# First transfers, statistics, angles and softmax division rearranged in a hybrid attention block on eight cores

### What does this kernel compute?

```python
h = rms_norm(x, attn_norm_g)
q_a, k_a, v_a, z_b, q_m = split(h @ w_in)          # 1024 -> 512, 128, 128, 512, 256
q_a, k_a = rope(q_a, positions), rope(k_a, positions)
o_a = swa_sink_attention(q_a, k_a, v_a, sinks)     # window of 128, softmax with a sink
u, v = split(gelu(z_b)); o_b = u * (w_s @ layer_norm(v) + b_s)
k_m, v_m = split(rms_norm(mem, mem_norm_g) @ w_mem_kv)
o_m = softmax(q_m @ k_m.T / 8) @ v_m               # 256 memory tokens, 4 heads
gates = sigmoid(h @ w_gate + b_gate)               # three gates of 1024
x = x + (gates_a * (o_a @ wb_a) + gates_b * (o_b @ wb_b) + gates_m * (o_m @ wb_m)) @ w_out
x = x + square(relu(rms_norm(x, ffn_norm_g) @ w_ff1)) @ w_ff2
return rms_norm(x, final_norm_g)
```

### What does the change do?

x and the first weights lie side by side in memory and come in four transfers, each with two 128-row blocks of x and their first weights, instead of nine pieces; the position row comes behind the first full strip. ScalarE squares two blocks at a time, and VectorE folds the squares in three halving additions before the products with ones. The angle arithmetic moves from VectorE to GpSimd, ahead of the swaps. ScalarE rather than VectorE takes the memory queries out of PSUM, their scale moving into the softmax. The attention, and with it the turning of the queries, comes two gates later. The division of the softmax goes from one VectorE operation to four on GpSimd.

```diff
@@ sync: loads
-            load_x(0)
-            load_first(0)
-            for j in range(1, FIRST):
-                load_x(j + 1)
-                load_first(j)
+            for j in range(FIRST):
+                part = slice(GAINS + j * PAIR if j else 0, GAINS + (j + 1) * PAIR)
+                sp.dma_start(XW[:, part], xw[:, part]).then_inc(first_loaded[j], 16)
+            load(4)
             sp.dma_start(POS[:], pos[0:1, :].partition_broadcast(P).squeeze(1)).then_inc(pos_loaded, 16)
-            load(4)
+            load(5)
...
@@ tensor
-            def token_stat(src, pitch, out, starts, name):
+            def token_stat(src, out, starts, name):
                 for j, t in enumerate(starts):
-                    for k in range(KC):
-                        last = pe.matmul(out[:, j:j + 1], src[:, k * pitch + t:k * pitch + t + P], ones[:, 0:1],
-                                         start=k == 0, stop=k == KC - 1)
+                    last = pe.matmul(out[:, j:j + 1], src[:, t:t + P], ones[:, 0:1], start=True, stop=True)
                 last.then_inc(name, 1)
...
-            pe.wait_ge(sig["x_squared"], KC)
-            token_stat(x_sq, TH, bank(5), WINDOWS, sig["x_stat"])
+            pe.wait_ge(sig["x_sum"], 3)
+            token_stat(x_sq, bank(5), WINDOWS, sig["x_stat"])
...
-                pe.wait_ge(sig["p_ready"], n + 1)
+                pe.wait_ge(sig["p_ready"], 4 * (n + 1))
...
-                    if g == 3 * n + 3:
+                    if g == 3 * n + 3 + ATTEND:
                         swa_turn(n)
...
-                    if g == 15 + 4 * t:
+                    if g == 15 + ATTEND + 4 * t:
                         mem_turn(t)
...
@@ scalar
             split_hi(4)
-            for k in range(3):
-                x_square(k)
+            split_hi(5)
+            for j in range(FIRST):
+                x_squares(j)
             for i in range(TOGETHER):
                 evict(i)
-            split_hi(5)
-            for k in range(3, KC):
-                x_square(k)
...
+            evict_qm(0)
             split_hi(16)
+            evict_qm(1)
...
@@ vector
             split_lo(4)
+            split_lo(5)
+            def fold(tile, width, steps, squared, name):
+                dve.wait_ge(squared, 4)
+                for i in range(steps):
+                    n = width >> (i + 1)
+                    if i:
+                        dve.wait_ge(name, i)
+                    dve.tensor_tensor(tile[:, 0:n], tile[:, 0:n], tile[:, n:2 * n], ALU.add).then_inc(name, 1)
+            fold(x_sq, KC * TH, 3, sig["x_squared"], sig["x_sum"])
...
-            dve.wait_ge(pos_loaded, 16)
-            dve.tensor_scalar(ang[:], POS[:], col(C_INVF), None, ALU.mult).then_inc(sig["angle_step"], 1)
...
-                if s in (Z_S, QM_S, QM_S + 1):
-                    turn_queries((Z_S, QM_S, QM_S + 1).index(s))
+                if s == QM_S:
+                    fold(mem_sq, KC * MEM, 3, sig["mem_squared"], sig["mem_sum"])
...
-                dve.tensor_tensor(p3, p3, st[:, ST_RDEN:ST_RDEN + 4].unsqueeze(2).to_broadcast([P, 4, width]), ALU.mult)\
-                    .then_inc(sig["p_ready"], 1)
...
                 gate_slot(g)
+                if g == 0:
+                    turn_queries(0)
+                    turn_queries(1)
+                if g == 1:
+                    turn_queries(2)
...
@@ gpsimd
+            pool.wait_ge(first_loaded[0], 16)
+            pool.wait_ge(pos_loaded, 16)
+            pool.tensor_scalar(ang[:], POS[:], col(C_INVF), None, ALU.mult).then_inc(sig["angle_step"], 1)
+            pool.wait_ge(sig["angle_step"], 1)
+            pool.tensor_scalar(turns[:], ang[:], 1.0 / 6.283185307179586, ROUND, ALU.mult, ALU.add)\
+                .then_inc(sig["angle_step"], 1)
+            pool.wait_ge(sig["angle_step"], 2)
+            pool.tensor_scalar(turns[:], turns[:], -ROUND, None, ALU.add).then_inc(sig["angle_step"], 1)
+            pool.wait_ge(sig["angle_step"], 3)
+            for j, part in enumerate(TWO_PI_PARTS):
+                pool.tensor_scalar(COS[:], turns[:], -part, None, ALU.mult).then_inc(sig["angle_step"], 1)
+                pool.wait_ge(sig["angle_step"], 4 + 2 * j)
+                pool.tensor_tensor(ang[:], ang[:], COS[:], ALU.add).then_inc(sig["angle_step"], 1)
+                pool.wait_ge(sig["angle_step"], 5 + 2 * j)
+            pool.tensor_scalar(ang[:], ang[:], 3.1415925, -3.1415925, ALU.min, ALU.max).then_inc(sig["angle"], 1)
             pool.wait_ge(sig["act_evicted"], 1)
             swap_halves(k_rot, k_raw, sig["k_swapped"])
             pool.wait_ge(sig["act_evicted"], 5)
             swap_halves(q_rot, q_raw, sig["q_swapped"])
             pool.wait_ge(sig["x_ms"], 1)
             power(st[:, ST_RSTD:ST_RSTD + 3], st[:, ST_MS:ST_MS + 3], 3, sig["x_rstd"])
...
+            def normalise(i, width):
+                pool.wait_ge(sig["rden_done"], i + 1)
+                for c in range(4):
+                    p = probs[i % 2][:, c * width:(c + 1) * width]
+                    pool.tensor_scalar(p, p, st[:, ST_RDEN + c:ST_RDEN + c + 1], None, ALU.mult).then_inc(sig["p_ready"], 1)
```

More of the change, by code:

```diff
@@ L39 @@
 MASKED = -1e31
-X_PARTS = (0, 1, 2, 4, 6, KC)
 WINDOWS = (0, HALO, TH - P)
 FIRST, TOGETHER = 4, 3
+PAIR = 2 * TH + 2 * TOGETHER * P
+ATTEND = 2
 Q_S, V_S, U_S, Z_S, QM_S = 4, 6, 7, 9, 11
@@ L55 @@
 RAW_SLOTS, W_SLOTS = 4, 4
-WARM = 5
+WARM = 6
 LO_AHEAD = W_SLOTS - 1
@@ L77, with build @@
 ST_X1_SUM, ST_R2, ST_Y_SUM = 56, 58, 60
+ST_QSCALE = 48 + 16
 TWO_PI_PARTS = (6.28125, 0.00193023681640625, 5.062669515609741e-06, 7.6936233e-09)
 ROUND = 12582912.0
-def build(nc, xT, memT, pos, first, weights, small, gfin, yT):
+def build(nc, xw, memT, pos, weights, small, gfin, yT):
     ctx = ExitStack()
@@ L116, in build @@
         gate_in = [sb(f"gate_in{j}", [P, T]) for j in range(2)]
-        st = sb("st", [P, 64])
+        st = sb("st", [P, 66])
         neg_sink = sb("neg_sink", [P, 4])
@@ L123, in bank @@
             return PS[:, 512 * i + o:512 * i + o + n]
-        X = XC[:, GAINS:GAINS + KC * TH]
-        col = lambda c, n=1: XC[:, c:c + n] if c < GAINS else C[:, c - GAINS:c - GAINS + n]
+        pairs = XW[:, GAINS:GAINS + FIRST * PAIR].rearrange("p (j c) -> p j c", c=PAIR)
+        col = lambda c, n=1: XW[:, c:c + n] if c < GAINS else C[:, c - GAINS:c - GAINS + n]
         ident, ones = col(C_IDENT, P), col(C_ONES, P)
         f32 = lambda ap: ap.bitcast(F32)
-        X3 = X.rearrange("p (k t) -> p k t", t=TH)
+        x_at = lambda k, t0=0: XW[:, GAINS + k // 2 * PAIR + k % 2 * TH + t0:GAINS + k // 2 * PAIR + (k % 2 + 1) * TH]
+        first_w = lambda j: pairs[:, j, 2 * TH:PAIR]
+        q_raw, q_rot, q_rope = (pairs[:, :, 2 * TH + j * T:2 * TH + (j + 1) * T] for j in range(3))
         G3 = G[:].rearrange("p (s t) -> p s t", t=T)
@@ L140, in build @@
         probs = [mem_x[:, j * 1024:(j + 1) * 1024] for j in range(2)]
-        relu = [q_raw[:, j * T:(j + 1) * T] for j in range(2)]
-        hid = [q_raw[:, (2 + j) * T:(3 + j) * T] for j in range(2)]
+        relu = [q_raw[:, j, :] for j in range(2)]
+        hid = [q_raw[:, 2 + j, :] for j in range(2)]
         warm = z_y[:, 0:T]
@@ L146, in build @@
         raw_loaded = [sem(f"raw_loaded{j}") for j in range(RAW_SLOTS)]
-        half_loaded = [sem(f"half_loaded{j}") for j in range(2)]
-        x_loaded = [sem(f"x_loaded{j}") for j in range(5)]
+        first_loaded = [sem(f"first_loaded{j}") for j in range(FIRST)]
         mem_loaded = [sem(f"mem_loaded{j}") for j in range(2)]
@@ L181, in load @@
             def load(s):
[L182 to L186, removed]
+                if s >= FIRST + RAW_SLOTS:
+                    sp.wait_ge(sig["w_lo"], s - RAW_SLOTS - HALVED + 1)
                 sp.dma_start(RAW[s % RAW_SLOTS][:], weights[s - FIRST, :, :]).then_inc(raw_loaded[s % RAW_SLOTS], 16)
             half = KC * MEM // 2
[L191 to L205, removed]
-            load_x(0)
-            load_first(0)
-            for j in range(1, FIRST):
-                load_x(j + 1)
-                load_first(j)
+            for j in range(FIRST):
+                part = slice(GAINS + j * PAIR if j else 0, GAINS + (j + 1) * PAIR)
+                sp.dma_start(XW[:, part], xw[:, part]).then_inc(first_loaded[j], 16)
+            load(4)
             sp.dma_start(POS[:], pos[0:1, :].partition_broadcast(P).squeeze(1)).then_inc(pos_loaded, 16)
-            load(4)
+            load(5)
             sp.dma_start(C[:, 0:C_BS - GAINS], small[:, 0:C_BS - GAINS]).then_inc(small_loaded, 16)
-            for s in range(5, 8):
+            for s in range(6, 8):
                 load(s)
@@ L317, in proj @@
             def proj(s):
-                if s > Q_S:
+                if s >= V_S:
                     bank_free(s)
                 at, width = (0, TH) if s == V_S else (HALO, T)
-                strip(s, bank(3 if s == Q_S else s % 2, width), H, TH, at, width)
```

(124 more changed lines are left out.)

108 lines of the change are left out of this document (58 added, 50 removed).

### What did one profiled run look like?

The page is one execution under the profiler, slowest core; times in us unless marked ns, Lnnn a source line. Parts: engine busy times, 40 slices in busy tenths (PEclk is TensorE's granted clock), DMA queues, the critical chain, the costliest instruction groups (busy, mean ns, idle before and its releaser), DMA issues.

```text
span 402.4 us, 6775 instructions; the slowest of 8 cores (395.3 to 402.4 us)
## 1 busy us (share of the span) xinstructions
PE 384.0 (95%) x2755; PEld 361.9 (90%) x2755; DVE 252.7 (63%) x358; ACT 209.0 (52%) x357; POOL 25.1 (6%) x37
## 2 busy tenths in 40 slices
PE   7789999999999999999899999999999999999990
PEld 5789999999999999999899998899889988999880
DVE  2582586587877865699875674376644774366534
ACT  4475472377666644444555584365444653456421
POOL 0022000000100000356000000000000000000000
PEclk9696898999999999999999999999999999999997
DMA  7899254435344354535673667644854567445303
GB/s 177 257 303 290 80 151 139 157 114 182 124 158 156 113 167 150 201 108 165 205 254 114 203 180 250 197 143 173 248 193 136 182 206 237 162 158 183 131 0 104
DMA packets 20078, 68.95 MB, mean 171 GB/s; under 512 B 2320, under 2 KB 3088, under 8 KB 20048
## 3 DMA queue, kind: packets, MB, share of 16 engines
q1 hardware_dynamic: 19728, 67.84, 52.0%
q0 software_dynamic: 320, 0.69, 0.6%
HBM read 66.78 MB, written 1.05 MB: 169 GB/s over the span
## 4 chain that ended last, share of the span: by engine, by line
issue 53%; PE 35%; DMA 4%; DVE 4%; POOL 2%; ACT 1%; SPq 0%; POOLq 0%; DVEq 0%
PE PS L241 9%; PE PS L242 8%; PE PS L243 8%; DMA RAW<-weights 3%; PE PS L293 3%; DMA XC<-xT 1%; PE PS L281 1%; PE PS L275 1%; PE PS L277 1%; PE PS L276 1%; POOL z_raw L1183 1%; DVE z_raw L1061 1%; POOL z_raw L1181 1%; DVE M_lo L1067 1%; DVE W_lo L784 1%
## 5 line engine op out<-in xcount | busy, mean ns | idle before, releaser
L784 DVE TENSOR_TENSOR W_lo<-RAW,W_hi 128x1024 fp32r<-128x1024 f32 (+1 forms) x120 | 149.1, 1245 | 42.1 <-ACT W_hi L550 38.9
L550 ACT ACTIVATE W_hi<-RAW 128x1024 fp32r<-128x1024 f32 (+1 forms) x120 | 125.8, 1049 | 90.0 <-PE PS L531 42.9
L241 PE MATMUL PS<-H_hi,W_hi 128*128 128x256 f32 (+1 forms) x504 | 145.8, 289 | 1.6 <-DVE W_lo L784 1.6
L242 PE MATMUL PS<-H_lo,W_hi 128*128 128x256 f32 (+1 forms) x504 | 144.0, 286 | 0.0
L243 PE MATMUL PS<-H_hi,W_lo 128*128 128x256 f32 (+1 forms) x504 | 144.0, 286 | 0.0
L241 PEld LDWEIGHTS PS<-H_hi,W_hi 128*128 128x128 f32 x504 | 97.7, 194 | 4.7 <-issue 4.1
L242 PEld LDWEIGHTS PS<-H_lo,W_hi 128*128 128x128 f32 x504 | 97.7, 194 | 0.1
L243 PEld LDWEIGHTS PS<-H_hi,W_lo 128*128 128x128 f32 x504 | 97.7, 194 | 0.0
L1096 DVE TENSOR_TENSOR q_raw<-q_raw 128x256 f32<-128x256 f32 x32 | 13.6, 425 | 35.9 <-ACT q_raw L751 35.9
L751 ACT ACTIVATE q_raw<-PS 128x256 f32<-128x256 f32 x32 | 12.3, 384 | 35.9 <-PE PS L243 35.6
L529 PE MATMUL PS<-W_hi,M_hi 128*128 128x512 f32 x64 | 25.0, 390 | 0.0
(11 more groups left out here) (170 smaller groups left out, 548.4 us busy)
## 6 DMA issues: line engine op xcount, KB each, us to landing
RAW<-weights SPq DMA_DIRECT2D x117, 512.0 KB, 3.9
RAW<-first SPq DMA_DIRECT2D x3, 384.0 KB, 9.1
mem_x<-memT SPq DMA_DIRECT2D x2, 512.0 KB, 7.5
yT<-G SPq DMA_DIRECT2D x4, 256.0 KB, 3.0
XC<-xT SPq DMA_DIRECT2D x3, 320.0 KB, 8.3
C<-small SPq DMA_DIRECT2D x1, 640.0 KB, 7.5
q_rot<-q_raw POOLq DMA_DIRECT2D x4, 128.0 KB, 6.5
mem_x<-gfin SPq DMA_DIRECT2D x1, 512.0 KB, 5.3
```

The source lines that it names most:

```text
L241: pe.matmul(out, wh, hi, start=start, stop=False, skip_group_check=shared)
L242: pe.matmul(out, wh, lo, start=False, stop=False, skip_group_check=shared)
L550: act.activation(W_hi[s % W_SLOTS][:, 0:n], RAW[s % RAW_SLOTS][:, 0:n], ACT.Copy).then_inc(sig["w_hi"], 1)
L784: dve.tensor_tensor(W_lo[s % W_SLOTS][:, 0:n], RAW[s % RAW_SLOTS][:, 0:n], f32(W_hi[s % W_SLOTS][:, 0:n]), ALU.subtract).then_inc(sig["w_l ...
```

### How fast was the old version?

| what | value |
|---|---|
| time, median of 3 runs | 404.21 us (403.49 to 405.56) |
| profiled execution, its time | 404.35 us |
| profiled execution, span of the slowest core | 402.4 us |
| TensorE (PE) busy | 384.0 us, 95% |
| VectorE (DVE) busy | 252.7 us, 63% |
| ScalarE (ACT) busy | 209.0 us, 52% |
| GpSimd (POOL) busy | 25.1 us, 6% |
| longest waits of PE for VectorE's low part: first strips (L311), later strips (L241) | 2.7 us, 1.6 us |

### What was expected?

TensorE, nearly always busy, was taken to bound the kernel. Terms 9.9 + 4.2 + 1.6 + 1.0 - 3.0 - 1.5 = 12.2 us saved gave 392 us; it predicted 392.5 us, range 387 to 399.

### What happened to the run time?

Slower: a run takes 4.4% more time than it did.

The changed kernel takes 421.9 us (median of 4 runs, 421.5 to 422.6) beside 404.0 us before: the ratio is 1.044, 95% interval 1.040 to 1.047. It is slower by 18 us, on the other side of the forecast of 392.5 us.

What follows compares the result with a forecast made beforehand.

Steps and rivals of the forecast that it cites:

- 1.5 us for the divisions: Attention steps: four GpSimd divisions have one strip, 2.9 us, before TensorE turns the result; 1.5 us of waiting for memory halves.
- 3 us given back ahead of the gates: Before the gates: GpSimd's in-order queue ends angles near 28 us, power near 33.5, while TensorE reaches the spread near 31.
- savings of 16.7 us: Ahead of the gates: 9.9 us from sums of squares, 4.2 clock, 1.6 query strip wait, 1.0 first strips.
- The product side: Sums of squares on TensorE: folding cuts 7.84 us for x and 3.47 for mem to 1.0 and 0.4, saving 9.9.
- the 1.6 us wait of a query strip: Before the gates: the strip waits for its low part, split only after the angles; moving them closes 1.6 us.
- 4.2 us for normal products: Before the gates: without long one-column stretches the halved clock goes, returning some 2.4 and 1.8 us.
- the strongest way to the other side: GpSimd twice as slow beside busy VectorE: spread waits 10 us, clock 3, six attention steps 2 each; near 407 us; slower 0.05.

### Why was the prediction wrong?

The change made the kernel slower, 404.0 to 421.9 us, because TensorE waits for the softmax division that moved to GpSimd. With that division alone added to the kernel before, the time rose by 15.6 us; with it alone put back on VectorE in the changed kernel, the time fell by 16 us to 405.7; and with GpSimd doing all its divisions but TensorE not waiting for them it fell to 407.1. The loss lies in the gate stage, the 24 strips of gate weights with the attention worked in between them, which grew from 81.3 to 101.0 us (median of the eight cores): 9.9 us are waits for the divisions, 2.6 us a wait for queries that are now turned late, and the rest is nearly all the halved clock behind these waits, estimated at 7.2 us from the granted clock.

**The step that failed: 1.5 us for the divisions.** The prediction gave the four divisions of an attention step the time of one strip, 2.9 us, before TensorE transposes the result, counted 1.5 us of waiting for the two memory halves, and booked nothing for the four steps of the window attention and nothing for the clock behind a wait. Measured were 7.2 us and 2.8 us, and with the clock the gate stage lost 16.2 us to the divisions (its median with the division on GpSimd less that with it on VectorE), so some 6 us to the clock. Three things were mis-sized. TensorE was idle already 2.1 us after GpSimd began. A division of 256 columns took GpSimd 0.92 us where VectorE split no weights, so four need 3.7 us by themselves, where VectorE had needed 1.22 us for all four together. And a division that met VectorE's split of a weight strip took 1.8 to 2.2 us; two of every four did, which made 5.5 to 5.8 us. By these rows some 3 us of the 7.2 would have come without VectorE's work, and 4 us came of it (an estimate). The one price of GpSimd arithmetic on a tile that the prediction names is an addition of 256 columns that took 0.74 us, the shortest of its kind in the trace; the same line also had entries of 1.6 us. VectorE was busy for 31.0 of the 40 us from 80 to 120 us before the change, so company was to be expected.

**The next step that failed: 3 us given back ahead of the gates.** Of savings of 16.7 us the prediction kept 13.7 there; 0.8 came on the slowest core, and 2.2 by the median of the cores. The product side was right: the sums of squares fell from 7.84 to 1.30 us for x and from 3.47 to 1.01 for mem, the 1.6 us wait of a query strip closed, and TensorE began the strip behind them, v, 7.6 us sooner (slowest core of each kernel). But the angles took 14.7 us on GpSimd, from 19.9 to 34.6 us (forecast: 17 to 28). They began late because the position row, now sent behind the first full strip, landed only then, and they ran slower than forecast. The two swaps took 4.5 us more, and x's statistic stood behind them: TensorE waited 4.1 us for it on the slowest core and 5.0 to 8.6 us on the others, in place of 3. The prediction also left out that the products with a column of ones, which add up the squares, wait for VectorE's folds, 2.3 and 1.9 us. With the angles back on VectorE, where they took 3.6 us, the time fell from 403.3 to 396.7.

**The clock did not come back.** The prediction booked 4.2 us for normal products that would no longer run at the halved clock. It put the halving down to the one-column products alone; but in the changed kernel TensorE waited just before those products and before the statistic was spread to all partitions, and the granted clock was 0.50 behind these waits all the same, from 30 to 34 us, from 42 to 46 us and from 64 to 68 us. Between 20 us and the gates the lowered clock cost an estimated 5.2 us before the change and 5.1 after it, as medians of the cores. No run separates a wait from the short products behind it; behind the divisions stand no one-column products, and the clock fell there too. It is not the same each time: behind the same wait of 1.9 us for the fold, the mean clock between 62 and 80 us was 0.81 on the slowest core of the changed kernel and 1.00 on that of the kernel with the division back on VectorE.

**What it did not see:** the queries are now turned in the first two gates, and the first scores waited 2.6 us for them; with the turning put back ahead of the gates, in the kernel with the division on VectorE, 2.4 us went.

**What was right:** TensorE bounds the kernel and what its queue loses arrives at the end: from the last gate on, every core took 238.3 to 240.1 us before the change and after it. And the strongest way to the other side, GpSimd twice as slow beside a busy VectorE with long waits behind it, is in the main what happened. It was priced at 407 us, but its own terms come to about 412 us: 404.2 less the savings of 16.7, plus 10 for the spread, 3 for the clock and six times 2 for the attention. In hindsight a chance of 0.05 for the slower side was too little, since that way needed only that VectorE be busy, which the profile showed.

Of the change, the wide transfers, the folded squares, the memory queries on ScalarE and the later attention together are worth 1.9% (396.7 us against 404.1 in the same series). The gain lies ahead of the gates, which begin at 71.5 us in place of 79.2 (medians of the cores). These four were not taken apart.

### What carries over to other kernels?

Work taken from a busy engine to an idle one must be priced in the new engine's company, and against its deadline: count from the moment the input is there to the moment the bound engine wants the output, here 2.1 us for 5.8 us of work. Price it from rows of the same operation, and from more than one of them. An engine that works in order delays everything queued behind the moved work, so look for a short step on the critical path, here a power of 0.9 us, behind the long one. Here, closing a stretch of slow short products did not bring the clock back, because waits took its place. Compare a stage on all cores: one core's time can agree with another kernel's by chance.

### What did the runs show of the hardware?

GpSimd and VectorE slow each other. Here are the four divisions of the last memory half in the changed kernel, and the splits of weight strips on VectorE (timeline, one instruction at a time):

```profile
164.95 1.81 POOL L1193 TENSOR_SCALAR mem_x<-mem_x,st 128x256 f32<-128x256 f32 x1 [14.48 <-DVE st L954]
166.74 0.92 POOL L1193 TENSOR_SCALAR mem_x<-mem_x,st 128x256 f32<-128x256 f32 x1
167.64 1.93 POOL L1193 TENSOR_SCALAR mem_x<-mem_x,st 128x256 f32<-128x256 f32 x1
169.55 0.92 POOL L1193 TENSOR_SCALAR mem_x<-mem_x,st 128x256 f32<-128x256 f32 x1
```

```profile
164.77 1.20 DVE L783 TENSOR_TENSOR W_lo<-RAW,W_hi 128x1024 fp32r<-128x1024 f32 x1
167.56 1.22 DVE L783 TENSOR_TENSOR W_lo<-RAW,W_hi 128x1024 fp32r<-128x1024 f32 x1
```

The two that lie beside a split for a microsecond or more take twice as long as the other two. It is the same on all eight cores: of the eight divisions of 256 columns the four that lie so take 1.8 to 2.2 us, the other four 0.92. A GpSimd multiplication of 320 columns by a constant took 2.13 and 1.86 us while VectorE folded or split. With VectorE idle it took half as long (core 1 of the changed kernel):

```profile
31.23 1.01 POOL L1174 TENSOR_SCALAR COS<-turns 128x320 f32<-128x320 f32 x1
```

The clamp of the same shape, 0.45 us at 34.1 us, is another operation, and it also ran beside an idle VectorE. In the other direction, the fold on VectorE took 4.05 us beside the angle steps and 2.87 us with GpSimd nearly idle (only issuing transfers); over the eight cores it took 3.9 to 4.3 us in the changed kernel and 2.87 on each with the angles on VectorE. VectorE's timeline in the changed kernel and with the angles on VectorE:

```profile
24.62 4.05 DVE L826 TENSOR_TENSOR G<-G 128x1280 f32<-128x1280 f32 x3 [1.28 <-ACT G L576]
```

```profile
26.50 2.87 DVE L826 TENSOR_TENSOR G<-G 128x1280 f32<-128x1280 f32 x3
```

The page "GPSIMD Engine Reference" of the Trainium skill, section 1 (Specifications), says that GpSimd shares its access to SBUF with VectorE, with contention when VectorE reads two inputs from there; the fold and the splits do, and the numbers agree. Its section 4.1 (Engine selection) calls GpSimd roughly at line rate for operations with one input: of the steps with 320 columns the clamp comes near that, 0.45 us where VectorE needs 0.33 for the same clamp, but the multiplication does not, 1.01 us even beside an idle VectorE.
